# Expert output stores issued by SyncE among the weight loads, in a two-layer attention and mixture-of-experts trunk

## The edit

The eight stores of `y` go from GpSimd's queue to SyncE's. There each is issued between the loads of units 17 and 18 of an expert (`SLOTS + 4` is 18): block 0 during the first expert, block e during expert e. It waits for the same count of `ye_rdy` as before. The steps before whose splits the pieces of the picked rows are added change from 18, 20, 22 to 15, 18, 21 for the first three; the other five stay.

```diff
-PICK_AT = (18, 20, 22, 24, 27, 29, 32, 35)
+PICK_AT = (15, 18, 21, 24, 27, 29, 32, 35)
...
             for m in range(SLOTS, PER_EXP):
+                if m == SLOTS + 4:
+                    sp.wait_ge(ye_rdy, 1)
+                    sp.dma_start(y_rows[0:P, :], y).then_inc(y_out, 16)
                 sp.wait_ge(lo_rdy, N_DENSE + m - SLOTS + 1)
                 load(w_moe[m], moe_slot(m)[0])
             sp.wait_ge(order_rdy, 1)
             with sp.Fori(1, N_EXP) as e:
                 which = sp.value_load(order[0:1, bass.ds(e, 1)], min_val=0, max_val=N_EXP - 1)
                 for j in range(PER_EXP):
+                    if j == SLOTS + 4:
+                        sp.wait_ge(ye_rdy, e * 2 + 1)
+                        sp.dma_start(y_rows[bass.ds(e * P, P), :], y).then_inc(y_out, 16)
                     sp.wait_ge(lo_rdy, e * PER_EXP + (N_DENSE + j - SLOTS + 1))
                     load(w_moe[which * PER_EXP + j], moe_slot(j)[0])
...
-            def store_y(n):
-                pool.wait_ge(ye_rdy, 2 * n + 1)
-                pool.dma_start(y_rows[n * P:(n + 1) * P, :], y).then_inc(y_out, 16)
...
-                store_y(n - 1)
-            store_y(N_EXP - 1)
             pool.wait_ge(flag_rdy, 1)
             pool.wait_ge(y_out, 16 * N_EXP)
             pool.wait_ge(ga_ps, N_EXP)
```

## The computation

```python
def moe_swiglu(x, w_router, w_gate, w_up, w_down):
    logits = jnp.dot(xt, w_router)
    top_logit, top_e = lax.top_k(logits, TOP_K)           # 2 of 8
    gate = jax.nn.softmax(top_logit, axis=-1)
    ...
    y_rows = lax.map(expert_block, (x_rows, block_e))     # swiglu of each expert's tokens
    y_rows = y_rows * row_w[:, None]
    return jax.ops.segment_sum(y_rows, row_tok, num_segments=n_tok)

x = layer_norm(ALPHA * x + mix, o_ln1_g[i], o_ln1_b[i])
ffn = moe_swiglu(x, w_router[i], w_gate[i], w_up[i], w_down[i])
x = layer_norm(ALPHA * x + ffn, o_ln2_g[i], o_ln2_b[i])
```

## Baseline

| | |
|---|---|
| median of 3 runs | 1328.16 us (1328.15 to 1330.09) |
| the profiled execution | 1328.16 us, span in the trace 1326.0 us |
| granted TensorE clock, mean | 0.997 |
| PE busy | 1289.0 us (97%) |
| DVE busy | 1106.7 us (83%) |
| ACT busy | 963.0 us (73%) |
| POOL busy | 58.4 us (4%) |
| `raw<-w_moe` loads | 336 of 1 MB, median 24.0 us from issue to landing |
| `y_rows<-work` stores | 8 of 0.5 MB from POOL's queue, median 8.6 us to landing |

### Its profile

The page is one execution under the profiler, slowest core; times in us unless marked ns, Lnnn a source line. Parts: engine busy times, 40 slices in busy tenths (PEclk is TensorE's granted clock), DMA queues, the critical chain, the costliest instruction groups (busy, mean ns, idle before and its releaser), DMA issues.

```text
span 1326.0 us, 17875 instructions
## 1 busy us (share of the span) xinstructions
PE 1289.0 (97%) x6630; PEld 1066.9 (80%) x6630; DVE 1106.7 (83%) x1029; ACT 963.0 (73%) x946; POOL 58.4 (4%) x82
## 2 busy tenths in 40 slices
PE   9999999999999999999899999999999999999996
PEld 9988888889987888777677788877778887777884
DVE  5647655556576899999999988999998899999997
ACT  6646544445675677899898877789877779987774
POOL 1200000000001030000000000000000000002000
PEclk9999999999999999999999999999999999999998
DMA  9925555554407999999999999999999999999991
GB/s 362 400 68 218 194 190 189 190 191 144 143 1 281 421 408 422 406 421 421 395 423 421 407 421 422 409 408 422 420 408 422 421 397 421 421 422 419 422 392 37
DMA packets 65183, 444.17 MB, mean 335 GB/s; under 512 B 7816, under 2 KB 8224, under 8 KB 13648
## 3 DMA queue, kind: packets, MB, share of 16 engines
q1 hardware_dynamic: 59184, 421.79, 78.9%
q0 software_dynamic: 5776, 21.22, 4.2%
q10 hardware_dynamic: 144, 0.07, 0.0%
HBM read 430.46 MB, written 12.59 MB: 334 GB/s over the span
## 4 chain that ended last, share of the span: by engine, by line
PE 67%; DVE 18%; issue 9%; ACT 3%; DMA 2%; SPq 1%; DVEq 0%; ACTq 0%
PE ps L596 16%; PE ps L598 16%; PE ps L597 15%; DVE wlo L1612 13%; PE ps L660 6%; PE ps L661 3%; PE ps L1179 3%; PE ps L1174 2%; DMA raw<-w_moe 2%; PE ps L1138 2%; PE ps L1059 1%; ACT raw L1275 1%; ACT whi L1219 1%; PE ps L813 1%; PE ps L755 1%
## 5 line engine op out<-in xcount | busy, mean ns | idle before, releaser
L1612 DVE TENSOR_TENSOR wlo<-raw,whi 128x2048 fp32r<-128x2048 f32 x395 | 892.6, 2286 | 118.4 <-ACT whi L1219 117.2
L1219 ACT ACTIVATE whi<-raw 128x2048 fp32r<-128x2048 f32 x228 | 436.6, 1916 | 132.8 <-PE ps L598 127.2
L1548 ACT ACTIVATE whi<-raw 128x2048 fp32r<-128x2048 f32 x168 | 313.9, 1910 | 20.2 <-PE ps L1174 16.2
L596 PE MATMUL ps<-whi,xt 128*128 128x512 f32 (+1 forms) x616 | 243.2, 395 | 5.5 <-DVE xt L1958 3.0
L598 PE MATMUL ps<-whi,xt 128*128 128x512 f32 (+1 forms) x616 | 238.6, 387 | 0.0
L597 PE MATMUL ps<-wlo,xt 128*128 128x512 f32 (+1 forms) x616 | 238.3, 387 | 0.0
L596 PEld LDWEIGHTS ps<-whi,xt 128*128 128x128 f32 x616 | 115.7, 188 | 33.4 <-DVE wlo L1612 4.4
L598 PEld LDWEIGHTS ps<-whi,xt 128*128 128x128 f32 x616 | 115.7, 188 | 24.2
L597 PEld LDWEIGHTS ps<-wlo,xt 128*128 128x128 f32 x616 | 115.9, 188 | 22.0
L1179 PE MATMUL ps<-wlo,xt 128*128 128x512 f32 x448 | 124.3, 399 | 6.3 <-DVE wlo L1612 3.9
L660 PE MATMUL ps<-xt,whi 128*128 128x512 f32 x352 | 124.7, 399 | 0.0
(11 more groups left out here) (309 smaller groups left out, 1428.7 us busy)
## 6 DMA issues: line engine op xcount, KB each, us to landing
raw<-w_moe SPq DMA_DIRECT2D x336, 1024.0 KB, 24.0
raw<-w_dense SPq DMA_DIRECT2D x61, 1024.0 KB, 5.0
x_slots<-hth POOLq DMA_DIRECT2D x16, 256.0 KB, 13.7
raw<-vec_rows POOLq DMA_DIRECT2D x4, 1024.0 KB, 7.4
y_rows<-work POOLq DMA_DIRECT2D x8, 512.0 KB, 8.6
raw<-w_dense SPq DMA_DIRECT2D x4, 512.0 KB, 7.5
biasb<-x_slots POOLq DMA_DIRECT2D x12, 128.0 KB, 8.1
x<-x_in SPq DMA_DIRECT2D x2, 512.0 KB, 5.6
```

Source lines behind the costliest of these rows:

```text
L596: mm(o, lh, rh, start=start, stop=False)
L1219: A(unit(whi, j), raw[:, slot * UNIT:(slot + 1) * UNIT], ACT.Copy).then_inc(hi_rdy, 1)
L1548: A(unit(whi, j), raw[:, s * UNIT:(s + 1) * UNIT], ACT.Copy).then_inc(hi_rdy, 1)
L1612: dve.tensor_tensor(unit(wlo, j), raw[:, slot * UNIT:(slot + 1) * UNIT], unit(whi, j).bitcast(F32), ALU.subtract).then_inc(lo_rdy, 1)
```

## On the chip

Change in run time: +0.92%.

| | before | after |
|---|---|---|
| median | 1329.12 us (4 runs, 1328.15 to 1330.66) | 1341.10 us (4 runs, 1341.01 to 1342.81) |
| the profiled execution, its span | 1328.16 us, 1326.0 us | 1342.93 us, 1340.8 us |
| granted TensorE clock, mean | 0.997 | 0.992 |
| `y_rows<-work` stores, median to landing | 8.6 us | 22.8 us |

The ratio is 1.0092, with a 95% interval of 1.0075 to 1.0109: the changed kernel is slower by about 12 us. In a later comparison on one chip it was 1.0095 (1.0080 to 1.0111), 1340.59 us beside 1327.57 us.

What follows compares the result with a forecast made beforehand. The prediction took TensorE to bound the kernel in the last expert. Its pause of about 10 us, less 1 us for a smaller store and calmer queue, gave 1328.2 + 9 = 1337 us, range 1331 to 1341 us.

Steps and rivals of the forecast that it cites:

- of the eight stores only the last matters: Over all experts: nothing put on seven stores or the memory traffic; the eighth, ahead of the last expert's unit 18, matters.
- the store stands in line behind the weight loads: Last expert, SyncE's queue: some eleven loads stand in line, loads issued there land 31.9 us later, the store in its turn.
- When it lands: Last store in SyncE's queue: issued near 1198.2 us when step 0's split ends, landing near 1230 us.
- How long the gathers take: Four gathers after the last store: 20.6 us from first start to last landing, as before; picked rows there near 1251 us.
- 1 us off for a smaller store and a calmer queue: Last expert: 1 us taken off for a store half as large as a load and gathers finding the queue calmer.
- How long TensorE stands: Last expert, unit 18: its split done at 1254 us, where TensorE would have begun near 1244 us; about 10 us lost.
- the loss was taken to be the pause alone, less 1 us: Last expert: TensorE loses about 10 us that nothing gives back; less 1 us, 9 us are added to 1328.2 us.
- how long VectorE stands: Last expert, before step 15's split: VectorE wants the picked rows from 1240.1 us and stands for about 11 us.

## Afterwards

### Why the prediction missed, though its main mechanism was right

The loss has one main cause, which the experiments isolate: the last of the eight output stores, now in SyncE's queue, lands at 1228.3 us instead of 1204.8 us, and VectorE waits for the rows gathered from it ahead of the split that TensorE needs next. With that one store put back in GpSimd's queue and the seven others left among the weight loads, the kernel took 1329.46 us beside 1328.03 us before, where the whole change takes 1341.10 us. With all eight stores moved but the first piece of the picked rows back at step 18, it took 1330.82 us. With only the steps changed it took 1327.92 us. So the late store alone costs 2.8 us and the earlier step alone nothing, and together they cost 12 to 13 us: the late store makes the rows come near 1252 us, and step 15 asks for them at 1240.5 us. The forecast said 1337 us, with 1331 to 1341 us; the median lies 4 us above the forecast and just past the upper end.

- **That of the eight stores only the last matters** (the forecast put nothing on the seven others) was right in the main. With the seven others moved and the last put back the ratio was 1.0011 (1.0002 to 1.0020), which is 1.4 us; what these are stays open.
- **That the store stands in line behind the weight loads** was right: it landed 25.8 us after its issue, as the loads beside it did (26.1 us), where from GpSimd's queue it took 8.5 us. The Trainium skill, on the page "DMA: Bandwidth & Descriptors", section "Queues, rings and completion order", says that each DMA engine takes the descriptors of one ring in ring order and goes round between the rings that have work. By that a store in a ring of its own passes the loads queued in another, and one in their ring does not; the traces agree, with 8.5 and 25.8 us.
- **When it lands** (forecast near 1230 us) came out at 1228.3 us by luck, through two errors that nearly cancel. The forecast took the store to be issued at 1198.2 us, when the split of step 0 ends, with 31.9 us to land. But the split that ends at 1198.2 us is the one ahead of step 0: the trace has sixteen splits from 1195.93 to 1237.86 us, so the steps from the first to the last are fifteen, not fourteen, and 2.8 us long, not 3.0. Step 0's split ended at 1200.8 us in the changed kernel, the load that waited for it was issued first and took 1.3 us, and the store was issued at 1202.56 us, 4.4 us later than forecast. It then took 25.8 us, 6.1 us less than forecast. The 31.9 us were read where the old store and the gathers shared the DMA engines with the loads, with 2.5 MB of their own, which at 420 GB/s take 6.0 us by my estimate; in the changed kernel the gathers come later. That this is the reason is inferred: the loads took 31.2 to 31.9 us in all three profiles with the store in GpSimd's queue, and 24.7 to 26.1 us in all five with it in SyncE's.
- **How long the gathers take** (forecast 20.6 us from the first start to the last landing, as before) was 23.4 us in one profile of the changed kernel (1229.2 to 1252.6 us) and 21.3 us in the other (1230.2 to 1251.5 us). The forecast took 1 us off for a smaller store and a calmer queue. The store landed only 0.3 us faster than the loads beside it, the gathers were no shorter, and the DMA engines were at full share (0.99 to 1.03) while they ran, so none of it came.
- **How long TensorE stands** (forecast about 10 us) was 11.5 us in one profile and 8.9 us in the other. That it takes nearly all of VectorE's wait was right (12.1 and 9.5 us of waiting), though it is VectorE that runs up to three units ahead of TensorE, where the forecast says it the other way round.
- **The step that failed: the loss was taken to be the pause alone, less 1 us.** The forecast's sum has no term for what follows the pause. There TensorE ran at a granted clock of 0.50, which is 1.2 GHz, with its matmuls 0.427 us apart instead of 0.227 us: 14 of them after the pause of 11.5 us, 9 after that of 8.9 us. That cost 2.9 and 2.0 us more. With the pause filled by 40 matmuls that compute nothing for the kernel, the clock stayed at 1.00, and the median was 1338.23 us beside 1340.59 us on the same chip. The sum of the first profile is then 0.4 (a later start of the last expert) + 11.5 + 2.9 = 14.8 us, the difference of the spans (1340.8 and 1326.0 us). For the second it is 1.9 + 8.9 + 2.0 = 12.8 us, where the spans (1338.6 and 1326.0 us) differ by 12.6 us.

The Trainium skill, on the page "TensorE: Matmul & The Clock Gate", section "What's actually happening", says that the engine's clock passes at either the full or the half rate and falls to the half when it has been idle. Both profiles of the changed kernel show those two levels behind the pause, with spacings of 0.427 and then 0.227 us, and the run with the pause filled shows no fall.

The range was too narrow at its upper end for a second reason: how long VectorE stands differs from one execution to the next by 2.9 us (12.1, 9.6, 9.5 and 9.2 us in four profiles with the store late and the piece at step 15), with the start of the last expert and the issue and landing of the four gathers. The forecast had one number for it.

### What to carry to other kernels

A small store that somebody waits for doesn't belong in the queue that streams the weights: its latency there is the depth of the queue (26 us), not its size, and seven stores that nobody waits for say nothing about the eighth. Before a transfer is moved to another queue, follow its completion to the first instruction that waits for it and compare the two times. Take its issue from what stands ahead of it in the issuing engine's program, here a load that waits for a split, and remember that a landing time read from a trace holds the other traffic of that stretch: without the store and the gathers beside them the loads landed in 26 us instead of 32 us. A pause of TensorE of about 10 us costs more than itself: add the matmuls that follow at half clock, here 2 to 3 us.

### What the runs showed of the hardware

- A pause of TensorE of 8.9 to 11.5 us let the granted clock fall to 0.50 for 4.0 to 6.1 us of work after it. A wait of 0.4 us, in the run with the first piece at step 18, left it at 1.00.
- A 128x128 float32 matmul of 128 columns, two records in the trace, took 0.22 us at full clock: 96 of them lasted 21.4 us and 40 of them 8.9 us.
- In the middle of the kernel, from 740 to 760 us, the granted clock is 1.00 in some executions and 0.91 or 0.83 in others (0.91 with the stores in either queue, 0.83 twice, both times with stores in SyncE's), and the times of one kernel lie up to 3.2 us apart (1326.89 to 1330.04 us for the kernel before on one chip). What decides it was not looked into.
